# A recurrent mixer's value projection, cut in two around the narrow products of an inverse

## The chip, the cores and the metric

The kernel runs on 1 core of one Trainium2 chip. A core has a matrix engine (TensorE, PE in the rows, with its weight load as PEld), a vector engine (VectorE, DVE), a scalar engine (ScalarE, ACT), GpSimd (POOL) and SyncE (SP), which issues DMA transfers. The engines run side by side and wait for each other on counters. The metric is the device time of one execution in microseconds (us). Before the change it is 2498.44 us, the median of 3 runs (2497.37 to 2499.34).

## The reference

Two blocks follow each other, in float32: a first one of 512 tokens and width 1024 with attention, pooling and two feed-forward parts, and a second one whose even layer is an RWKV-7 mixer over 256 context and 512 latent tokens. The change lies in that mixer. With `h` the 768 tokens of context and latents:

```
u = h @ w_in
r, k0, v, ... = split(u + (shift(u) - u) * mu)          # shift over neighbours: differs for context and latents
step:  sa = s @ kk_t
       s  = s * w_t - sa b_t + v_t k_t                   # one 64x64 state per head
       y_t = s @ r_t
```

There are 12 heads of 64 channels; the scan runs forward and backward, context first.

## The kernel before

The heads are worked in 6 pairs, numbered 0 to 5, of 128 channels. A pair's tokens are cut into 12 chunks of 64 for each of the two directions, 24 units in all. Inside a chunk the recurrence is a triangular system, so a unit's 64x64 matrix has to be inverted; between chunks a state is carried on. For pair `p`, with `q = p + 1` the next one, the order on TensorE is written out by hand:

1. `lora_pe(q)` and `pair_tiles_pe(q)`: the projections of the next pair, 128 channels each over 256 context and 512 latent columns and a depth of 1024 (8 products of 128x256 and 8 of 128x512 to a tile). The tiles are the keys, a gate, the queries and last the values `v{q}`, which go to PSUM banks 6 (context) and 7 (latents) through `tile_pe`.
2. `combine_pe(p)`: the last step of the inverse of pair p. VectorE inverts the 32x32 diagonal blocks (`inverse_head_dve`, `inverse_tail_dve`) and turns them back into `TC` ("inverse back", L2865). TensorE then makes the corner block of each unit in two groups of 48 narrow products (64 rows, 32 columns): the half products (L2887), which ScalarE copies to `ZH` (L2909), and the corners (L2897), which ScalarE copies to `TT` (L2914).
3. `walk_pe(p)`: the 12 steps over the chunks. In a step both directions pass from TensorE to ScalarE and back three times: the right side is copied to `PB` (L3043), the solution to `SC` (L3046), the state to `SC` (L3050).
4. `scores_pe(q)`: the scores and transposes of the next pair.

Pair 5 has no next pair: its part 1 is two gate tiles.

VectorE's order for pair p: masks, the inverse together with the decay sums and the mixed keys of pair q, then `mix_queries_dve(q)`, `mix_values_dve(q)` (which waits for the tile `v{q}`), `operands_dve(q)`, and at last `out_added_dve(p)`, which waits for the walk. In step 1 the walk waits for "mixed v" of pair q, since its output of the backward direction goes to banks 6 and 7.

A weight slab holds two tiles. `v{q}` is the second tile of its slab, so its last product marks "slab used", for which SyncE waits before it loads the slab after next into the same half of the ring (L273).

Of the kernel before, what the change touches and what calls it, by code (L numbers as in the profile page):

```python
# [13 lines left out]
P = 128  # L14
D = 1024
DT = D // P
# [11 lines left out]
RT = 6  # L28
# [118 lines left out]
PE, DVE, ACTE, POOL = "pe_done", "dve_done", "act_done", "pool_done"  # L147
# [1843 lines left out]
LAT, ALL = [(TC, T)], [(0, TC), (TC, T)]  # L1991
# [236 lines left out]
TILES = ["WL", "AL", "FOUR0", "FOUR1", "r0", "k0", "v0", "k1", "GF0", "r1", "GF1", "v1"]  # L2228
# [13 lines left out]
def half(h):  # L2242
    return slice(64 * h, 64 * h + 64)
# [28 lines left out]
    more(ol[:, :-GRID_W], pl[:, GRID_W:], 4).then_inc(*k.says(DVE, "mixed", *event))  # L2272


def tile_pe(k, tile, bank):

    pe, i = k.nc.tensor, TILES.index(tile)
    g = k.slab("ev_in", i // 2)
    wv = k.slab_view("ev_in", i // 2, DT, 2 * P)
    pe.wait_ge(*k.when("slab", g))  # L2280
    for b, (t0, tn) in enumerate(((0, TC), (TC, T))):
        for kk in range(DT):
            mm = pe.matmul(k.ps[:, bank + b, 0:tn], wv[:, kk, (i % 2) * P:(i % 2 + 1) * P], k.H[:, kk, t0:t0 + tn],  # L2283
                           start=(kk == 0), stop=(kk == DT - 1))
    mm.then_inc(*k.says(PE, "tile", tile))
    if i % 2:
        k.mark(PE, "slab used", g)
# [220 lines left out]
def start_tiles_pe(k):  # L2508

    pe = k.nc.tensor  # L2510
    pe.wait_ge(*k.when("four", 0))
    tile_pe(k, "r0", 4)
    lora_pe(k, 0)
    pe.wait_ge(*k.when("rate", 0, 0))
    tile_pe(k, "k0", 2)
    pe.wait_ge(*k.when("decay sigmoid", 0, 1))
    tile_pe(k, "v0", 6)
    channel_dft_pe(k)
    key_squares_pe(k, 0)
    time_dft_pe(k)  # L2520


def pair_tiles_pe(k, q):

    pe = k.nc.tensor
    pe.wait_ge(*k.when("decay sigmoid", q, 0))
    tile_pe(k, f"k{q}", 2)
    pe.wait_ge(*k.when("rate", q, 1))
    tile_pe(k, "GF0" if q == 1 else f"g{q - 2}", 0)
    pe.wait_ge(*k.when("decay sigmoid", q, 1))  # L2530
    tile_pe(k, f"r{q}", 4)
    if q == 1:
        pe.wait_ge(*k.when("four gate", 0))
        tile_pe(k, "GF1", 0)
    else:
        head_variance_pe(k, q - 2)
    key_squares_pe(k, q)
    pe.wait_ge(*k.when("rate", q, 0))
    tile_pe(k, f"v{q}", 6)


def last_tiles_pe(k):
# [54 lines left out]
def key_squares_pe(k, q):  # L2597

    pe = k.nc.tensor
    pe.wait_ge(*k.when("key square", q))  # L2600
    pe.wait_ge(*k.when("mixed", "k", q))
    wide_mm(k, 2, k.r("blk64"), k.KS, "key squares mm", q)
# [276 lines left out]
def combine_pe(k, p):  # L2879

    pe = k.nc.tensor
    back = k.TC[:].rearrange("p (c s) -> p c s", s=SLOTS)
    pe.wait_ge(*k.when("inverse back", p, 1))
    pe.wait_ge(*(k.when("head variance read", p - 1) if p else k.when("four gate", 1)))
    for u in range(NU):
        for h in range(2):
            mm = pe.matmul(k.ps[half(h), u // 16, (u % 16) * 32:(u % 16 + 1) * 32], k.SC[half(h), u, 0, :], back[half(h), :, u], start=True, stop=True)  # L2887
        if u == 15:
            mm.then_inc(*k.says(PE, "half product", p, 0))
    mm.then_inc(*k.says(PE, "half product", p, 1))  # L2890
    pe.wait_ge(*k.when("spread", p, 1))
    pe.wait_ge(*(k.when("key squares", p + 1) if p + 1 < RT else k.when("head gate", p)))
    for u in range(NU):
        if u % 15 == 0:
            pe.wait_ge(*k.when("half product kept", p, u // 15))
        for h in range(2):
            mm = pe.matmul(k.ps[half(h), 2 + u // 16, (u % 16) * 32:(u % 16 + 1) * 32],  # L2897
                           k.ZH[half(h), 32 * u:32 * u + 64], k.TT[half(h), u, 32:64], start=True, stop=True)
        if u == 15:
            mm.then_inc(*k.says(PE, "corner", p, 0))  # L2900
    mm.then_inc(*k.says(PE, "corner", p, 1))
# [195 lines left out]
def head_variance_pe(k, p):  # L3097

    pe = k.nc.tensor
    pe.wait_ge(*k.when("head squares", p))  # L3100
    if p < RT - 1:
        pe.wait_ge(*k.when("head gate", p))
    wide_mm(k, 0, k.r("blk64"), k.SQ, "head variance", p)
# [21 lines left out]
def rwkv_pe(k):  # L3125

    start_tiles_pe(k)
    scores_pe(k, 0)
    for p in range(RT):
        if p:  # L3130
            head_mean_pe(k, p - 1)
        if p + 1 < RT:
            lora_pe(k, p + 1)
            pair_tiles_pe(k, p + 1)
        else:
            last_tiles_pe(k)
        combine_pe(k, p)
        walk_pe(k, p)
        if p + 1 < RT:
            scores_pe(k, p + 1)  # L3140
    last_head_pe(k)
# [873 lines left out]
```

## Time and profile before

| | before |
|---|---|
| median of 3 runs | 2498.44 us |
| lowest, highest | 2497.37, 2499.34 us |
| profiled execution, first to last instruction (span) | 2494.1 us |
| profiled execution's own device time | not given; the median lies 4.3 us above its span |
| TensorE busy | 2334.1 us, 94% |
| VectorE busy | 1659.2 us, 67% |
| mean granted TensorE clock | 0.975 |

A row of a timeline gives the start in us from the span's start, the length in us, then engine, line of the kernel, operation, what is written and read, the tile of the array that is used, the shape and the count. Brackets give the idle time of the engine ahead of the row and who ended it. A float32 product leaves two records, so 48 products read x96. Rows of TensorE overlap, since its products are pipelined; the distance between starts tells what a group takes.

### The profile page before, as it was taken

The numbers are of one execution on the slowest core, as the hardware profiler recorded it, in microseconds if no ns is written. First come the engines' busy times: TensorE is split into PE (matmuls) and PEld (weight loads), VectorE is DVE, ScalarE is ACT, GpSimd is POOL, SyncE is SP. The second block draws the span as 40 slices with busy tenths as digits, with TensorE's granted clock in tenths as the row PEclk, the third lists the DMA queues.
The fourth block names the chain that finished last, engine by engine and source line by source line (L and its number), as shares of the span: only waits on it lengthen the run. The fifth ranks groups of instructions, "written<-read, shape, count | busy, mean of one in ns | idle before, by whom it ended". The sixth has DMA issues, their size and how long they took to land.

```text
span 2494.1 us, 39647 instructions
## 1 busy us (share of the span) xinstructions
PE 2334.1 (94%) x17066; PEld 1693.8 (68%) x17066; DVE 1659.2 (67%) x2800; ACT 640.2 (26%) x1314; POOL 235.9 (9%) x261
## 2 busy tenths in 40 slices
PE   7988889999997999999999999999997999999997
PEld 3675548888884688888756676676675654546973
DVE  3784378798799888879847879779787123232442
ACT  1323331111002311111043354444444212101111
POOL 2000000020541002024400000000000000000000
PEclk9999999999999999999999999999998999999999
DMA  8232135555432233343221101001010212111102
GB/s 329 90 113 76 60 134 169 172 170 181 161 131 89 85 128 126 135 139 132 95 98 70 40 19 35 21 20 37 3 36 19 85 51 84 51 52 66 35 18 101
DMA packets 42224, 227.99 MB, mean 91 GB/s; under 512 B 4737, under 2 KB 4865, under 8 KB 25793
## 3 DMA queue, kind: packets, MB, share of 16 engines
q1 hardware_dynamic: 21456, 140.56, 15.7%
q0 software_dynamic: 20016, 82.79, 9.8%
q8 instruction: 135, 2.21, 0.4%
q10 hardware_dynamic: 576, 2.11, 0.3%
q14 instruction: 41, 0.33, 0.0%
HBM read 219.14 MB, written 6.29 MB: 90 GB/s over the span
## 4 chain that ended last, share of the span: by engine, by line
PE 84%; DVE 11%; ACT 2%; issue 2%; DMA 1%; POOL 0%; SPq 0%; DVEq 0%; ACTq 0%; POOLq 0%
PE ps L683 20%; PE ps L2283 10%; PE ps L905 8%; PE ps L307 7%; PE ps L3383 3%; PE ps L2064 3%; PE ps L1039 3%; PE ps L455 2%; PE ps L1715 2%; PE ps L3572 2%; PE ps L2293 2%; PE ps L2302 2%; PE ps L3003 1%; PE ps L2971 1%; PE ps L2990 1%
## 5 line engine op out<-in xcount | busy, mean ns | idle before, releaser
L2283 PE MATMUL ps<-H,ring 128*128 128x256 f32 (+1 forms) x832 | 271.4, 487 | 5.4 <-ACT LW L2502 2.6
L683 PE MATMUL ps<-right_sums,left_sums 128*128 128x256 f32 x1056 | 242.8, 379 | 2.7 <-DVE left_sums L663 2.7
L2283 PEld LDWEIGHTS ps<-H,ring 128*128 128x128 f32 x832 | 157.4, 190 | 112.9 <-issue 92.8
L683 PEld LDWEIGHTS ps<-right_sums,left_sums 128*128 128x128 f32 x1056 | 200.5, 190 | 30.6 <-DVE left_sums L663 3.5
L307 PE MATMUL ps<-H,ring 128*128 128x512 f32 (+1 forms) x480 | 181.5, 535 | 0.9 <-DVE ls_tmp L3250 0.9
L683 PE MATMUL ps<-H,ring 128*128 128x256 f32 x704 | 164.2, 385 | 12.7 <-ACT H L626 12.7
L905 PE MATMUL ps<-G,ring 128*128 128x256 f32 x704 | 159.8, 379 | 0.0
L683 PEld LDWEIGHTS ps<-H,ring 128*128 128x128 f32 x704 | 134.6, 192 | 35.6 <-issue 12.8
L307 PEld LDWEIGHTS ps<-H,ring 128*128 128x128 f32 x480 | 91.1, 190 | 88.3 <-issue 84.9
L905 PEld LDWEIGHTS ps<-G,ring 128*128 128x128 f32 x704 | 133.8, 190 | 18.2
L377 POOL DMA_DIRECT2D ada_late<-ada_rest x104 | 56.2, 540 | 684.7 <-DVE mod L357 373.5
L750 ACT ACTIVATE C<-U,params_sb 128x512 f32<-128x512 f32 x44 | 35.9, 816 | 314.9 <-DVE U L775 314.9
L683 PE MATMUL ps<-H,left_sums 128*128 128x256 f32 x352 | 86.9, 388 | 0.0
L3383 PE MATMUL ps<-ring,H 128*128 128x256 f32 x384 | 85.9, 379 | 0.0
L2064 PE MATMUL ps<-O,ring 128*128 128x512 f32 (+1 forms) x256 | 83.6, 486 | 0.6 <-DVE H L2007 0.6
L683 PE MATMUL ps<-right_sums,ring 128*128 128x256 f32 x352 | 83.5, 379 | 0.0
L2007 DVE TENSOR_SCALAR H<-ps,scalars 128x512 f32<-128x512 f32 (+1 forms) x24 | 15.3, 661 | 97.7 <-ACT sq_ctx L2024 61.2
L3383 PEld LDWEIGHTS ps<-ring,H 128*128 128x128 f32 x384 | 72.0, 190 | 12.1 <-issue 3.1
L683 PEld LDWEIGHTS ps<-H,left_sums 128*128 128x128 f32 x352 | 68.2, 194 | 10.8 <-ACT H L626 1.4
L350 DVE CUSTOM_DVE_ANT_0 ada_late<-ada_late,c_row,params_sb 128x1024 f32<-128x1024 f32 x56 | 69.9, 1280 | 6.3 <-DMA ada_late<-ada_rest 6.2
L683 PEld LDWEIGHTS ps<-right_sums,ring 128*128 128x128 f32 x352 | 66.9, 190 | 9.1
L2064 PEld LDWEIGHTS ps<-O,ring 128*128 128x128 f32 x256 | 48.5, 190 | 34.0 <-issue 30.6
(593 smaller groups left out, 4704.2 us busy)
## 6 DMA issues: line engine op xcount, KB each, us to landing
ada_late<-ada_rest POOLq DMA_DIRECT2D x104, 512.0 KB, 3.7
ring<-w_up SPq DMA_DIRECT2D x44, 1024.0 KB, 4.8
ring<-w_down SPq DMA_DIRECT2D x16, 1024.0 KB, 4.9
ring<-od_in SPq DMA_DIRECT2D x16, 1024.0 KB, 4.8
ring<-ev_in SPq DMA_DIRECT2D x15, 1024.0 KB, 4.8
ada_early<-ada_rest POOLq DMA_DIRECT2D x24, 512.0 KB, 4.7
ada_first_sb<-ada_first SPq DMA_DIRECT2D x8, 1024.0 KB, 16.3
ring<-ab_in SPq DMA_DIRECT2D x7, 1024.0 KB, 6.4
```

The source lines that it names most:

```text
L307: mm = pe.matmul(k.ps[:, (n % deep) * nb + b, 0:tn], wv[:, kk, a * P:(a + 1) * P], rhs[:, kk, t0:t0 + tn], start=(kk == 0), stop=(kk == kt ...
L350: v.tensor_tensor_reduce(w, w, k.c_row[:], 1.0, bias, ALU.mult, ALU.add, k.MOD[part][:, tile, :])\
L377: g.dma_start(k.late[:, j % LATE, :], k.dram["ada_rest"][j]).then_inc(*k.lands(f"late_in{j % LATE}", "ada in", j))
L455: mm = pe.matmul(k.ps[:, n, :], k.W8[:, kk, n * P:(n + 1) * P], k.H[:, kk, 0:T], start=(kk == 0), stop=(kk == DT - 1))
L683: return pe.matmul(product(k, n, j), lhsT[:, i, :], rhs[:, i, :], start=(i == 0), stop=(i == 3))
L905: mm = pe.matmul(product(k, it, j), left[:, i, :], right[:, i, :], start=(i == 0), stop=(i == ni - 1))
L1039: mm = pe.matmul(k.ps[:, bank, :], wv[:, kk, (i % 2) * P:(i % 2 + 1) * P], k.H[:, kk, 0:T], start=(kk == 0), stop=(kk == DT - 1))
L1715: return pe.matmul(out, wv[:, kk, (n % 2) * P:(n % 2 + 1) * P], rhs, start=start, stop=stop)
L2064: mm = k.nc.tensor.matmul(k.ps[:, 2 * (n % 2) + b, 0:tn], wv[:, kk, (n % 2) * P:(n % 2 + 1) * P], k.O[:, kk, t0:t0 + tn], start=(start and ...
L2283: mm = pe.matmul(k.ps[:, bank + b, 0:tn], wv[:, kk, (i % 2) * P:(i % 2 + 1) * P], k.H[:, kk, t0:t0 + tn], start=(kk == 0), stop=(kk == DT ...
L2293: mm = k.nc.tensor.matmul(k.ps[:, bank + n, 0:tn], lhsT, rhs[:, t0:t0 + tn], start=True, stop=True)
L3383: mm = pe.matmul(k.ps[:, 3 + 4 * (u % 2), 0:256], k.H[:, kk, t * P:(t + 1) * P], wv[:, kk, :], start=(kk == 0), stop=(kk == DT - 1))
```

## The change

The tile `v{q}` is no longer made whole before `combine_pe(p)`. A new function makes one column part of it. The latent part (512 columns) stays where the tile was; the context part (256 columns) is issued in `combine_pe(p)`, between the half products and the corners, and with it the events "tile v" and "slab used". This is done for p = 0 to 4; `v0` and pair 5 are as before. Lines below 2283 move down by 11 or more, so the rows of the changed kernel bear other numbers: `tile_part_pe` is L2281, the half products L2899, the corners L2913.

```diff
+def tile_part_pe(k, tile, bank, b):
+
+    i = TILES.index(tile)
+    wv = k.slab_view("ev_in", i // 2, DT, 2 * P)
+    t0, tn = ALL[b]
+    for kk in range(DT):
+        mm = k.nc.tensor.matmul(k.ps[:, bank + b, 0:tn], wv[:, kk, (i % 2) * P:(i % 2 + 1) * P], k.H[:, kk, t0:t0 + tn],
+                                start=(kk == 0), stop=(kk == DT - 1))
+    return mm
...
     key_squares_pe(k, q)
     pe.wait_ge(*k.when("rate", q, 0))
-    tile_pe(k, f"v{q}", 6)
+    pe.wait_ge(*k.when("slab", k.slab("ev_in", TILES.index(f"v{q}") // 2)))
+    tile_part_pe(k, f"v{q}", 6, 1)
...
     mm.then_inc(*k.says(PE, "half product", p, 1))
+    if p + 1 < RT:
+        tile = f"v{p + 1}"
+        tile_part_pe(k, tile, 6, 0).then_inc(*k.says(PE, "tile", tile))
+        k.mark(PE, "slab used", k.slab("ev_in", TILES.index(tile) // 2))
     pe.wait_ge(*k.when("spread", p, 1))
```

TensorE before, from the last projection of pair 1's stretch to the first products of its walk. `H` holds the tokens, `ring` the weight slab, `SC` the units' matrices, `V_59` the turned values:

```order
L2283 MATMUL ps<-H,ring 128x256 [waits ring_full1,act_done]
L2283 MATMUL ps<-H,ring 128x256 x7
L2283 MATMUL ps<-H,ring 128x512 x8
L2887 MATMUL ps<-TC,SC 64x32 [waits act_done,dve_done]
L2887 MATMUL ps<-TC,SC 64x32 x47
L2897 MATMUL ps<-TT,ZH 64x32 [waits act_done]
L2897 MATMUL ps<-TT,ZH 64x32 x29
L2897 MATMUL ps<-TT,ZH 64x32 [waits act_done]
L2897 MATMUL ps<-TT,ZH 64x32 x17
L2952 MATMUL ps<-V_59,SC 64x64 [waits act_done]
```

The same place of TensorE in the changed kernel:

```order
L2281 MATMUL ps<-H,ring 128x512 [waits ring_full1,act_done]
L2281 MATMUL ps<-H,ring 128x512 x7
L2899 MATMUL ps<-TC,SC 64x32 [waits act_done,dve_done]
L2899 MATMUL ps<-TC,SC 64x32 x47
L2281 MATMUL ps<-H,ring 128x256 x8
L2913 MATMUL ps<-TT,ZH 64x32 [waits act_done]
L2913 MATMUL ps<-TT,ZH 64x32 x29
L2913 MATMUL ps<-TT,ZH 64x32 [waits act_done]
L2913 MATMUL ps<-TT,ZH 64x32 x17
L2968 MATMUL ps<-V_59,SC 64x64 [waits act_done]
```

The eight products of 256 columns stand behind the half products and their wait for VectorE, no longer ahead of them. Nothing else moves, on this engine or another.

## Rows read from the trace of the kernel before

**Rows 1.** The page: busy time, share, instructions; line shares of the last chain.
```profile
PE 2334.1 (94%) x17066; PEld 1693.8 (68%) x17066; DVE 1659.2 (67%) x2800; ACT 640.2 (26%) x1314; POOL 235.9 (9%) x261
...
PE 84%; DVE 11%; ACT 2%; issue 2%; DMA 1%; POOL 0%; SPq 0%; DVEq 0%; ACTq 0%; POOLq 0%
```

**Rows 2.** Timeline of TensorE, pair 1.
```profile
1521.27 10.48 PE L2283 MATMUL ps<-H,ring 128*128 128x256 f32 x32
1531.68 3.00 PE L2887 MATMUL ps<-TC,SC 64*64 64x32 f32 x96
1534.63 2.99 PE L2897 MATMUL ps<-TT,ZH 64*64 64x32 f32 x96
1538.72 0.69 PE L2952 MATMUL ps<-V,SC 64*64 64x64 f32 x8 [1.11 <-ACT TT L2914]
```

**Rows 3.** Timeline of VectorE, pair 1 (queries_values: first queries, then values).
```profile
1526.68 2.46 DVE L2865 STREAM_TRANSPOSE TC<-XT 32x1024 f32<-32x1024 f32 x2
...
1534.00 0.48 DVE L2265 TENSOR_SCALAR queries_values<-ps,MUX 128x256 f32<-128x256 f32 x1
...
1538.83 0.67 DVE L2649 TENSOR_SCALAR F<-A,params_sb,KA 128x768 f32<-128x768 f32 x1
...
1566.44 0.95 DVE L3058 TENSOR_TENSOR O<-O,ps 128x768 f32<-128x768 f32 x1 [9.36 <-PE ps L2945]
```

**Rows 4.** Timelines of TensorE and VectorE, pair 0, then pair 4.
```profile
1432.11 3.00 PE L2887 MATMUL ps<-TC,SC 64*64 64x32 f32 x96
...
1419.88 2.46 DVE L2865 STREAM_TRANSPOSE TC<-XT 32x1024 f32<-32x1024 f32 x2
...
1831.89 3.00 PE L2887 MATMUL ps<-TC,SC 64*64 64x32 f32 x96
...
1826.90 2.46 DVE L2865 STREAM_TRANSPOSE TC<-XT 32x1024 f32<-32x1024 f32 x2
```

**Rows 5.** Timeline of TensorE: a wide product between narrow ones, and one among wide.
```profile
1577.45 1.56 PE L2293 MATMUL ps<-KS,rw_consts_sb 128*128 128x512 f32 x4
1578.94 0.33 PE L2690 MATMUL ps<-AR,A 64*64 64x128 f32 x2
...
1519.98 1.45 PE L2293 MATMUL ps<-KS,rw_consts_sb 128*128 128x512 f32 x4
```

**Rows 6.** Windows of TensorE, pair 1: us, PE busy (x), granted clock, DMA.
```profile
1531.70:1537.60 5.90, 5.90 (x193) 1.00 0.54 181
1538.30:1538.70 0.40, 0.00 (x0) 0.50 0.00 0
1538.70:1541.20 2.50, 2.20 (x40) 0.50 0.01 3
1545.10:1549.10 4.00, 3.81 (x136) 1.00 0.01 4
```

**Rows 7.** The same of pair 2, its walk's first step.
```profile
1638.50:1640.50 2.00, 1.51 (x40) 1.00 0.00 0
```

**Rows 8.** The same of pair 5: both narrow groups, then the walk.
```profile
1917.40:1927.90 10.50, 10.45 (x192) 0.50 0.01 3
1934.20:1938.00 3.80, 3.68 (x126) 1.00 0.02 4
```

**Rows 9.** Timeline of ScalarE: the copies that begin walk steps, pair 1, then pair 2.
```profile
1541.91 0.43 ACT L3043 COPY PB<-ps 128x64 f32<-128x64 f32 x2 [0.47 <-PE ps L2990]
1544.99 0.43 ACT L3043 COPY PB<-ps 128x64 f32<-128x64 f32 x2 [0.50 <-PE ps L2990]
...
1562.44 0.34 ACT L3043 COPY PB<-ps 128x64 f32<-128x64 f32 x2 [0.31 <-PE ps L2990]
1564.61 0.34 ACT L3043 COPY PB<-ps 128x64 f32<-128x64 f32 x2 [0.31 <-PE ps L2990]
...
1641.25 0.43 ACT L3043 COPY PB<-ps 128x64 f32<-128x64 f32 x2 [0.46 <-PE ps L2990]
...
1664.88 0.34 ACT L3043 COPY PB<-ps 128x64 f32<-128x64 f32 x2 [0.31 <-PE ps L2990]
```

## Prediction

> **What bounds the kernel now.** I read the page first: TensorE is busy for 94% of the span and 84% of the chain that ended last runs over it [rows 1]. Moving its work costs or gives nothing by itself; only a wait, a product's start-up or the clock can. So I went to the timeline of the stretch. In pair 1 the value tile starts at 1521.27, the half products at 1531.68, the corners at 1534.63, each group on the heels of the one before; the only idle time is 1.11 us ahead of the walk, for ScalarE's copies of the corners (1538.72) [rows 2]. In particular the corners do not wait for the half products' copies: there is no bracket at L2897. A product put between the two groups hides no wait there.
>
> VectorE's timeline tells how near it is. Its turned inverse is done at 1526.68 + 2.46 = 1529.14, and the half products, which need it, start 2.54 us later [rows 3]. That is all the slack the value tile gives VectorE.
>
> The clock rows come last. TensorE runs at 1.00 (2.4 GHz) through both narrow groups of pair 1, falls to 0.50 (1.2 GHz) in the gap behind the corners and is back at 1545.1, after 6.8 us [rows 6]. In pair 2 it holds until the walk's first step is nearly over [rows 7]. Pairs 0, 3 and 4 lie between these. In pair 5 both groups run 10.5 us without a break at 0.50 and do not raise it; the walk's later steps do [rows 8].
>
> **The change part by part.**
>
> Products. None is added or removed; 8 of 256 columns move, in five places. The whole tile takes 1531.68 - 1521.27 = 10.41 us for 768 columns, so the latent part 6.94 and the context part 3.47 us [rows 2].
>
> Wait for the inverse. In pair 1 TensorE now reaches the half products at 1521.27 + 6.94 = 1528.21, and the inverse is there at 1529.14: 0.93 us idle. The tile's 3.47 us covered VectorE with 2.54 to spare; now 0.93 of it stick out. Pair 4: 1831.89 - 3.47 = 1828.42 against 1826.90 + 2.46 = 1829.36, so 0.94; pairs 2 and 3 give 0.92 and 0.93 in the same way. In pair 0 the inverse is done at 1422.34 and TensorE comes at 1432.11 - 3.47 = 1428.64: no wait [rows 3, 4]. Behind the waiting product stand the context part, the corners and the walk, so all of it is on the path. Sum 3.7 us. It can't be less than 0 nor, by the same rows, much above 4.
>
> Start-up. The context part is a wide block with narrow ones on either side. The trace has such a block elsewhere: L2293 starts at 1577.45 and the next narrow product at 1578.94, 1.49 us; among wide products the same two take 1521.27 - 1519.98 = 1.29 us [rows 2, 5]. I take the difference, 0.20 us, five times: 1.0 us. The ends are 0 (weights loaded ahead in full) and, from the same rows, twice that if each of the context part's two sides costs as much: 2.0 us. The Trainium skill (TensorE: Matmul & The Clock Gate, section "Architectural detail") says that this engine can pull a weight load ahead of running matmuls. By that the start-up would be near 0 and the sum 1.0 us lower; the row shows that it isn't hidden wholly, and the row decides.
>
> Value mixing on VectorE. "Tile v" comes later. In pair 1 the half products start at 1529.17, the context part ends at about 1529.17 + 2.95 + 3.47 + 0.20 = 1535.8, and the mixing takes 1538.83 - 1534.00 = 4.83 us: done at 1540.6 instead of 1538.8 [rows 2, 3]. The walk starts 1.1 us later, at 1539.8, and asks for it in its second step, which before began 3.19 us behind its start (1541.91) [rows 2, 9]: 1543.0. So 2.4 us are left (2.0 if that step runs at 1.00), nothing is lost. The operands behind it end 1.8 us later (pair 0: about 3), under VectorE's idle 9.36 us before the walk's end [rows 3]. Were that cover gone, the scores of the next pair would start later by as much.
>
> Slab load. "Slab used" comes some 4 us later and with it the load. The queue holds nothing urgent behind it: the slab is read in the next pair, tens of us on. Nothing.
>
> Copies of the half products. They now have 3.5 us of cover, and waited for nobody before: nothing.
>
> Clock. What precedes the fall in every pair is the end of the corners, the gap and the walk's sparse first step: 40 records in 2.0 to 2.5 us, against 136 in 4.0 later [rows 6, 7]. All of this stands behind the corners, and its order is untouched. The wide block comes ahead of the corners, at a time when the clock still holds in every pair. I take 0: one low spell of the same length in each pair. Bounds: with the clock at 1.00 throughout, a walk would last from its start 1641.25 - 1638.5 = 2.75 us for the first step plus ten steps of 1564.61 - 1562.44 = 2.17, 24.45 in all; pair 1 takes 1564.61 - 1538.72 = 25.89 and pair 2 1664.88 - 1638.5 = 26.4 [rows 2, 7, 9]. All five together, read in the same way, take 130.4, so the gain could reach 130.4 - 5 x 24.45 = 8.2 us. On the other side a step at 0.50 takes 1544.99 - 1541.91 = 3.08 [rows 9]; 6.8 us of low clock wholly inside such steps lose 6.8 x 0.91 / 3.08 = 2.0 each, 10.0 in five: 1.8 us more than now.
>
> Sum: 3.7 + 1.0 + 0 = 4.7 us. The profiled execution's span goes from 2494.1 to 2498.8; around it lie 4.3 us up to the median of the runs, which I leave: 2503.1 us.
>
> **The rivals.**
>
> The clock stays up. For it: the stretch without wide work is cut, from two groups, gap and first step to one group, gap and first step. The sum is 4.7 - 8.2 = -3.5: 2494.9 us. [...] Against it: the groups are at 1.00 already, and in pair 2 the last 2 us before the fall are all walk. I give it 0.18; in a quarter of it the gain passes 5 us.
>
> No wait and no start-up. The tile's halves are re-laid but VectorE finishes in time or the chain absorbs it: 0 to 1 us, 2498.9. Against it: four pairs agree within 0.02 us on the 0.93. Chance 0.12.
>
> The low spell slides into the walk. The sparse stretch starts 3.7 us closer to the walk than before, so the fall may come where pair 2 has it, behind the first step, and be paid in dense steps. Price 1.8, sum 6.5: 2504.9 us. It decides if most falls come more than 1 us behind the walk's start. For it: pair 2 has it already; against: pairs 1 and 4 have it ahead of the walk. Chance 0.15.
>
> **How the numbers follow.** About 0.2%, 5 us, is what a measurement of this kernel can tell from no change. My forecast has 0.55; its own range is 2501 to 2505, and 0.17 of it lies above 2503.4. Slower: 0.17 + 0.14 = 0.31. Faster: 0.05. Same: 0.64. The range runs from 2494.5, which takes in most of the clock rival, to 2505.5.
>
> **What would show it.** Right: a bracket of some 0.9 us from VectorE's `TC` ahead of the half products in pairs 1 to 4 and none in pair 0; about 3.7 us between the end of the half products and the corners; a granted clock of 0.50 for some 6.8 us around each walk's start. Wrong: a first walk step and its followers at 1.00 in most pairs; a start of the half products less than 0.3 us behind the latent part; a wait of the walk for VectorE's mixed values; or a second low spell between the two groups, which I leave out since the clock holds there through 6 us of narrow products.

## The result, and the profile after

| | before | after |
|---|---|---|
| median | 2497.87 us (2494.85 to 2499.34, 5 runs) | 2507.95 us (2504.07 to 2511.28, 5 runs) |
| ratio | 1 | 1.0045, 95% interval 1.0033 to 1.0058 |
| span of the profiled execution | 2494.1 us | 2509.9 us |
| mean granted clock | 0.975 | 0.970 |

The kernel became slower by about 10 us, 0.45%, twice what was forecast and outside the range. The second time it was timed, the ratio was 1.0036 (1.0022 to 1.0049).

The chain that ended last, on the profile's page, says where the path now runs: 18% of it lies on VectorE, where it was 11% [rows 1].

```profile
PE 77%; DVE 18%; issue 2%; ACT 2%; DMA 1%; POOL 0%; SPq 0%; DVEq 0%; ACTq 0%; POOLq 0%
```

TensorE's timeline of pair 1 in the changed kernel (L2899 the half products, L2281 the context part, L2913 the corners) answers to [rows 2]:

```profile
1528.76 3.03 PE L2899 MATMUL ps<-TC,SC 64*64 64x32 f32 x96 [0.90 <-DVE TC L2877]
1531.72 5.32 PE L2281 MATMUL ps<-H,ring 128*128 128x256 f32 x16
1536.97 2.99 PE L2913 MATMUL ps<-TT,ZH 64*64 64x32 f32 x96
1541.07 0.45 PE L2968 MATMUL ps<-V,SC 64*64 64x64 f32 x8 [1.11 <-ACT TT L2930]
```

and that of pair 3:

```profile
1735.09 3.00 PE L2899 MATMUL ps<-TC,SC 64*64 64x32 f32 x96 [0.90 <-DVE TC L2877]
1738.02 3.72 PE L2281 MATMUL ps<-H,ring 128*128 128x256 f32 x16
1741.67 2.99 PE L2913 MATMUL ps<-TT,ZH 64*64 64x32 f32 x96
```

Both have the bracket of 0.90 us; pair 0 has none:

```profile
1427.77 3.00 PE L2899 MATMUL ps<-TC,SC 64*64 64x32 f32 x96
1430.69 3.72 PE L2281 MATMUL ps<-H,ring 128*128 128x256 f32 x16
```

But the context part takes 1536.97 - 1531.72 = 5.25 us in pair 1 and 1741.67 - 1738.02 = 3.65 us in pair 3. The windows of pair 1 tell why (columns as in [rows 6]):

```profile
1528.80:1531.50 2.70, 2.70 (x94) 1.00 0.00 0
1531.60:1534.90 3.30, 3.30 (x14) 0.50 0.02 5
1535.00:1536.90 1.90, 1.90 (x10) 1.00 0.00 0
1537.00:1540.00 3.00, 2.96 (x97) 1.00 0.63 199
1541.00:1541.70 0.70, 0.45 (x8) 1.00 0.12 47
1541.80:1544.30 2.50, 2.19 (x44) 0.50 0.01 3
1548.70:1552.70 4.00, 3.81 (x140) 1.00 0.01 4
```

Most of the context part runs at 0.50. That spell is new; the one at the walk's start is still there, and falls 0.7 us behind the walk's first product, where pair 1 of before had it ahead [rows 6]. VectorE's mixed values were not late. Their mixing starts at 1537.08, behind 3.42 us of idle time, and is over when the next operation starts at 1541.91, which is before the walk's second step.

```profile
1537.08 0.48 DVE L2265 TENSOR_SCALAR queries_values<-ps,MUX 128x256 f32<-128x256 f32 x1 [3.42 <-PE ps L2281]
...
1541.91 0.67 DVE L2661 TENSOR_SCALAR F<-A,params_sb,KA 128x768 f32<-128x768 f32 x1
```

Single executions of either kernel scatter: the five of the table over 4.5 and 7.2 us, larger sets of later runs over up to 10 us (28 runs of before) and 13 us (7 of the changed kernel). So three profiles of each were taken. The means of three, in us:

| stretch | before | after | difference |
|---|---|---|---|
| up to the first of pair 1's projections | 1374.5 | 1374.8 | +0.3 |
| pairs 1 to 4, inverse ready to corners' start, without low clock | 4 x 5.49 | 4 x 6.64 | +4.6 |
| pair 0, half products' start to corners' start, without the 3.47 of the context part | 2.94 | 3.11 | +0.2 |
| low clock in the context parts | 0 | 3.2, 3.3, 4.8 | +3.8 |
| walks 0 to 4, first copy to last | 129.0 (127.8 to 129.8) | 131.4 (130.8 to 131.7) | +2.4 |
| pair 5's walk | 26.0 | 26.6 | +0.6 |
| rest of the mixer | | | +0.8 |
| from pair 5's sums to the end | 538.7 (538.0 to 540.1) | 540.0 (538.0 to 541.7) | +1.3 |
| span | 2493.5 | 2507.5 | +14.0 |

The timed medians differ by 10; the three profiles of each are a small draw from the scatter. They are also unevenly drawn: two of the three of before, but one of the three of the changed kernel, were taken on another chip, beside runs of before with a median of 2495.96 us instead of 2498.58. So the difference of the spans is no better a measure than that of the medians.

### The profile page after: what moved, and what is told of

It reads as the page before. It is cut to its first block, busy times and chain, and to the rows that moved or that the text cites. A ratio compares the mean times of both kernels' runs of the same rounds, so it can differ in the third digit from the quotient of the medians.

```text
span 2509.9 us, 39647 instructions
## 1 busy us (share of the span) xinstructions
PE 2344.5 (93%) x17066; PEld 1699.0 (68%) x17066; DVE 1655.9 (66%) x2800; ACT 639.9 (25%) x1314; POOL 235.8 (9%) x261
## 4 chain that ended last, share of the span: by engine, by line
PE 77%; DVE 18%; issue 2%; ACT 2%; DMA 1%; POOL 0%; SPq 0%; DVEq 0%; ACTq 0%; POOLq 0%
PE ps L683 20%; PE ps L905 7%; PE ps L307 7%; PE ps L3399 3%; PE ps L2064 3%; PE ps L2294 3%; PE ps L1039 3%; PE ps L455 2%; PE ps L1715 2%; PE ps L3588 2%; DVE tmp L2871 2%; DVE XT L2872 2%; PE ps L2313 2%; PE ps L2987 1%; PE ps L3019 1%
## 5 line engine op out<-in xcount | busy, mean ns | idle before, releaser
L2294 PE MATMUL ps<-H,ring 128*128 128x256 f32 (+1 forms) x672 | 219.0, 487 | 5.4 <-ACT LW L2513 2.6
L2294 PEld LDWEIGHTS ps<-H,ring 128*128 128x128 f32 x672 | 127.0, 190 | 93.8 <-issue 76.1
L683 PEld LDWEIGHTS ps<-H,ring 128*128 128x128 f32 x704 | 134.6, 192 | 35.5 <-issue 12.8
L307 PEld LDWEIGHTS ps<-H,ring 128*128 128x128 f32 x480 | 91.1, 190 | 88.3 <-issue 84.9
```

The costliest lines, as they stand in the source:

```text
L307: mm = pe.matmul(k.ps[:, (n % deep) * nb + b, 0:tn], wv[:, kk, a * P:(a + 1) * P], rhs[:, kk, t0:t0 + tn], start=(kk == 0), stop=(kk == kt ...
L683: return pe.matmul(product(k, n, j), lhsT[:, i, :], rhs[:, i, :], start=(i == 0), stop=(i == 3))
```

## The experiments

**The changed kernel again, twice.** No edit.

> The changed kernel once more, for a second profile of the same program. If the spell of 0.50 between the two narrow groups depends on when the wait falls, it stands in another number of the pairs 1 to 4 than two, while the distance from TC's end to the corners is 6.6 us in pairs without it and some 8.3 us in pairs with it. If it belongs to pairs 1 and 2 for a reason in the program, it stands there again. Time 2505 to 2510 us.

> The changed kernel, unchanged, for a third profile. Wait 0.9 us in each of pairs 1 to 4 and start-up 0.2 us; 0 to 2 of the four context parts with a spell of 0.50, at 1.6 to 3.3 us each. The sum of the five walks within 1 us of those of the kernel before, if the spells at the walk's start are as many and as long as there.

Measured: 2508.36 us (2500.07 to 2513.41, 7 runs) for the first; one run of 2506.37 for the second. In the first profile pair 1 alone has the spell between the groups, 6.8 us long, and its corners start 9.85 us behind the half products where 6.58 is the rule. In the second, pairs 2, 3 and 4 have one, pair 1 none:

```profile
1634.60:1637.80 3.20, 3.20 (x13) 0.50 0.02 5
1736.90:1740.20 3.30, 3.30 (x19) 0.50 0.02 5
1839.40:1842.70 3.30, 3.30 (x26) 0.50 0.02 5
```

So it belongs to no one pair. With those of the first profile, 6 of the 12 context parts of pairs 1 to 4 have it; a short one (3.4 us) costs 1.6 us and a long one (6.8 us) 3.3. Pair 0 never has it. The expectation of 0 to 2 in a profile was missed by one. That the walks' sum stays within 1 us of before was missed too: 130.8 against a mean of 129.0 (127.8 to 129.8).

**The kernel before again, twice.** No edit.

> The kernel before, unchanged, for a second profile. If what the changed kernel's profile loses behind pair 5 (3.7 us) and in pair 5 (2.2 us) depends on when low spells fall and not on the change, this profile differs from the first one of the same program by 1 to 4 us in the same stretches: 539 to 542 us from pair 5's sums to the end, instead of 538.1. If it belongs to the change, 538.1 again.

> The kernel before, unchanged, for a third profile; as for the second. The sum of the five walks, first copy to last, between 128.5 and 131.5 us.

Measured: spans 2492.9 and 2493.4; from pair 5's sums to the end 540.1 and 538.0. The same program thus has both of the values that were to be told apart, and the changed kernel's three read 541.7, 540.3 and 538.0. The loss behind pair 5 in its first profile lies within what the kernel before shows, but for 1.6 us. The sums of the five walks are 127.8 and 129.4, the first below the expected range, since in pairs 2, 3 and 4 of that profile the spell lasted 3.4 us and not 6.8.

**The wait filled.**

```diff
+    if 0 < p < RT - 1:
+        spare_pe(k, 6, 2)
     pe.wait_ge(*k.when("inverse back", p, 1))
```

`spare_pe(k, b, n)`, here and below, issues n extra products of 128x256 like those of the context part into bank b; nothing reads their results.

> The changed kernel, with two more wide products (128x256, result not used) ahead of the half products in pairs 1 to 4, so that TensorE works through the 0.9 us in which it waited for the inverse. Idle theory (the low spell between the two narrow groups comes from the wait together with the narrow group behind it): no granted clock of 0.50 between the latent part and the corners in any pair, distance from TC's end to the corners 6.6 us in all four pairs, total some 3 us under the changed kernel, 2503 to 2505 us. Order theory (a wide block between two narrow groups upsets the clock by itself): a spell of 0.50 in one or more context parts still, distance 8.3 us there, total 2507 or more.

Measured: 2503.61 us (11 runs), ratio 1.0020 (1.0011 to 1.0029). TensorE's timeline of its pair 1, L2894 being the two products:

```profile
1530.67 1.03 PE L2894 MATMUL ps<-H,consts_sb 128*128 128x256 f32 x4
1531.75 3.00 PE L2907 MATMUL ps<-TC,SC 64*64 64x32 f32 x96
1534.68 3.72 PE L2281 MATMUL ps<-H,ring 128*128 128x256 f32 x16
1538.33 2.99 PE L2921 MATMUL ps<-TT,ZH 64*64 64x32 f32 x96
```

and its windows:

```profile
1528.00:1531.90 3.90, 3.85 (x17) 1.00 0.00 0
1532.00:1535.50 3.50, 3.50 (x99) 1.00 0.00 0
1535.60:1538.60 3.00, 3.00 (x23) 1.00 0.02 5
```

The half products still start when the inverse comes, the corners 6.58 us later in all five pairs, and the clock is 1.00 through every context part. What the wait costs is still paid in full; what goes is the low clock, as the first theory of the expectation has it. One profile with no spell in four context parts could be luck where half of them have one, so all the profiles of this section count: of the context parts with 0.9 us of idle time ahead of the half products, 7 of 16 have the spell (three profiles of the changed kernel and `after_gap_filled` below), and of those without idle time, with two or eight products between the groups, 0 of 15. So the new spell goes with the idle time ahead of the narrow group; the wide block between narrow ones does not bring it by itself.

**Only two products between the groups.** `tile_part_pe` gets an argument for the part of the depth that it makes.

```diff
     tile_part_pe(k, f"v{q}", 6, 1)
+    tile_part_pe(k, f"v{q}", 6, 0, range(6))
...
-        tile_part_pe(k, tile, 6, 0).then_inc(*k.says(PE, "tile", tile))
+        tile_part_pe(k, tile, 6, 0, range(6, DT)).then_inc(*k.says(PE, "tile", tile))
```

> The changed kernel with only the last 2 of the 8 context products between the narrow groups, 6 ahead of them. They take 0.87 us of VectorE's 2.54 us of slack, so no wait. Idle theory: no wait, no spell between the groups, start-up of 0.2 us in five pairs, +1 us on the kernel before, 2499 us. Order theory: spells between the groups still, 2502 us or more. If the context part's cost is the start-up alone and larger than 0.2 us, the corners begin more than 3.2 us plus 0.87 behind the half products.

Measured: 2500.75 us (11 runs), ratio 1.0003 (0.9995 to 1.0012). No wait (the inverse is 1.66 us early), no spell between the groups:

```profile
1532.44 3.00 PE L2900 MATMUL ps<-TC,SC 64*64 64x32 f32 x96
1535.36 1.13 PE L2281 MATMUL ps<-H,ring 128*128 128x256 f32 x4
1536.42 2.99 PE L2914 MATMUL ps<-TT,ZH 64*64 64x32 f32 x96
```

The corners start 3.98 us behind the half products, 2.94 + 0.87 + 0.17: the start-up is 0.17 us whether two products stand there or eight. The time is 1.6 us above that of before, which the interval of the ratio does not tell from 0. Nothing is gained, since nothing waited between the groups.

**Pair 0 alone.** In the other pairs the context part goes back ahead of the half products.

```diff
+    if q > 1:
+        tile = f"v{q}"
+        tile_part_pe(k, tile, 6, 0).then_inc(*k.says(PE, "tile", tile))
+        k.mark(PE, "slab used", k.slab("ev_in", TILES.index(tile) // 2))
...
-    if p + 1 < RT:
+    if p == 0:
```

> The change for pair 0 alone, where the inverse is long done when TensorE arrives. Idle theory: +0.2 us of start-up, no wait, no spell between the groups, the spell at the walk's start as before: 2498 us, within 1 us of the kernel before. Order theory: a spell in pair 0's context part or a longer walk, +1.5 us or more in this pair.

Measured: 2498.29 us (11 runs), ratio 0.9996 (0.9988 to 1.0005). Half products at 1427.97 straight behind the latent part, corners 6.58 us later, clock 1.00 in between. Where VectorE is early, the move costs nothing that the medians can show.

**The gap ahead of the walk filled, in the kernel before.**

```diff
     mm.then_inc(*k.says(PE, "corner", p, 1))
+    if p + 1 < RT:
+        spare_pe(k, 0, 2)
```

> The kernel before, with two more wide products (128x256, result not used) between the corners and the walk in pairs 0 to 4, in the 1.11 us in which TensorE waited for ScalarE's copies. Theory of the gap (the low spell at the walk's start comes from the end of the narrow group, the gap and the sparse first step together): clock 1.00 through the walk's start, first copy to last 24.1 us instead of 25.9, gain near 7 us less some 0.5 for start-up, 2491 to 2492 us. Rival (the narrow groups or the first step alone let the clock fall): low spells stay, 2498 to 2499 us.

Measured: 2491.20 us (6 runs), ratio 0.9968 (0.9956 to 0.9979). Timeline of its pair 1 (L2882 the two products) and its windows:

```profile
1534.63 2.99 PE L2903 MATMUL ps<-TT,ZH 64*64 64x32 f32 x96
1537.55 1.13 PE L2882 MATMUL ps<-H,consts_sb 128*128 128x256 f32 x4
1538.72 0.45 PE L2960 MATMUL ps<-V,SC 64*64 64x64 f32 x8
```

```profile
1537.00:1538.80 1.80, 1.75 (x27) 1.00 0.00 0
1538.90:1541.40 2.50, 1.78 (x52) 1.00 0.01 3
1541.40:1545.00 3.60, 3.40 (x118) 1.00 0.02 5
```

The walk starts when it did (4.09 us behind the corners' start) and runs at 1.00; the five walks take 122.7 us where three profiles of before have 127.8 to 129.8. There is no low spell from pair 0's walk to pair 4's. 0.87 us of wide work in this gap does what 3.47 us between the groups did not. The walks account for 6.3 us (122.7 against a mean of 129.0) of the 8 on the medians; where the rest lies isn't settled. Nor is it whether the products had to be wide: no run fills the gap with narrow ones.

**The same in the changed kernel.** The edit is the same.

> The changed kernel with two wide products (128x256, result not used) between the corners and the walk in pairs 0 to 4. If wait and low spells are separate costs: walks of 24.4 us in pairs 0 to 4 at a clock of 1.00, 7 to 8 us under the changed kernel, 2500 us; the wait of 0.9 us and spells between the narrow groups as in the changed kernel. If the wide block ahead of the corners had in some way taken over the gap's part, the gain is under 3 us.

Measured: 2499.04 us (11 runs), ratio 0.9999 (0.9991 to 1.0008). The walks take 24.35 to 25.6 us, and one pair, 3, has the spell between the groups:

```profile
1729.40:1736.00 6.60, 6.60 (x41) 0.50 0.01 2
1736.20:1740.00 3.80, 3.80 (x101) 1.00 0.46 153
```

The two costs stand apart: this kernel gains 9 us on the changed one, and stays 8 us above the kernel before with its gap filled.

**The gap filled with real work.**

```diff
-    tile_pe(k, f"v{q}", 6)
+    pe.wait_ge(*k.when("slab", k.slab("ev_in", TILES.index(f"v{q}") // 2)))
+    tile_part_pe(k, f"v{q}", 6, 1, range(DT))
+    tile_part_pe(k, f"v{q}", 6, 0, range(DT - 2))
...
     mm.then_inc(*k.says(PE, "corner", p, 1))
+    if p + 1 < RT:
+        tile = f"v{p + 1}"
+        tile_part_pe(k, tile, 6, 0, range(DT - 2, DT)).then_inc(*k.says(PE, "tile", tile))
+        k.mark(PE, "slab used", k.slab("ev_in", TILES.index(tile) // 2))
```

> The kernel before with the last 2 of the 8 context products of the value tile between the corners and the walk in pairs 0 to 4: the gap filled with real work. TensorE reaches the half products 0.87 us earlier and has 1.7 us to spare against the inverse. Walk at 1.00 as with the gap filled, 24.4 us, but the mixed values come later: they start with the tile at the corners' end plus 0.9 and take 4.8 us, some 0.8 us after the walk's second step asks for them. Net 2490 to 2492 us. Rival (the wait for the mixed values is longer, or lets the clock fall): 2495 us or more.

Measured: 2498.35 us (11 runs), ratio 1.0001 (0.9993 to 1.0010): the rival was right. TensorE's waits over the mixer list five of 1.1 us for the mixed values inside the walk:

```profile
PE ps L2950 <- DVE queries_values L2264: 5.5, 5, 1.1
```

Two of its walks also have a low spell (pairs 0 and 4), which begins 4.7 and 5.0 us into the walk, near the end of that wait: the filled gap did not protect these two from the next one. The walks take 25.7 to 27.7 us and 134.0 in all, 11.3 more than with the gap filled by spare products. The step with the wait makes up 7.7 of them: it takes 3.66 us in three pairs and 4.07 in two, where it takes 2.29 there. The expectation had priced this wait at 0.8 us a pair.

**Pair 5's wait filled too.** The gap is filled in pairs 0 to 4 as above (not in 6, as the expectation says), and in pair 5:

```diff
+    if p == RT - 1:
+        pe.wait_ge(*k.when("head variance read", p - 1))
+        spare_pe(k, 0, 18)
     pe.wait_ge(*k.when("inverse back", p, 1))
```

> The kernel before with the gap filled as before in all 6 pairs, and with 18 wide products (128x256, result not used) in pair 5, where TensorE waits 8.8 us for the inverse. Theory: pair 5's two groups run at 1.00, 2.9 us each instead of 5.1, ScalarE's copies begin 2 us sooner behind them, and the walk takes 24.4 us instead of 25.5 to 27.7: 5 to 7 us under the kernel with pairs 0 to 4 filled, 2485 us. Rival (the clock does not depend on the wait in pair 5): no less than 2490 us.

Measured: 2488.72 us (5 runs), ratio 0.9954 (0.9942 to 0.9966). Pair 5's groups take 2.94 us each and the walk starts 4.09 us behind the corners' start, 5.14 and 6.16 before. But a low spell fell at 1921.3, 1 us into the walk behind the unfilled gap, and the walk took 27.2 us. The time is 2.5 us under the kernel with gaps filled in pairs 0 to 4 alone, where 5 to 7 were expected.

**All six gaps, and 19 products in pair 5.**

> The kernel before with two wide products in the gap ahead of the walk in all 6 pairs (the kernel named all_filled has them in pairs 0 to 4 only, although its expectation says 6) and 19 in pair 5's wait for the inverse. Theory of the gap: pair 5's walk too runs at 1.00 and takes 24.4 us where all_filled's profile has 27.2; 2 to 3 us under all_filled, 2486 us. Rival: its low spell comes from something else than the gap and stays; 2488.7 us.

The gap is filled in pairs 0 to 5, and 19 products stand in pair 5's wait. Measured: 2485.92 us (2479.51 to 2487.42, 5 runs), ratio to the runs of before beside it (2495.96 us) 0.9954 (0.9941 to 0.9968). TensorE's timeline and windows of its pair 5:

```profile
1910.70 3.00 PE L2896 MATMUL ps<-TC,SC 64*64 64x32 f32 x96 [0.66 <-DVE TC L2865]
1913.65 2.99 PE L2906 MATMUL ps<-TT,ZH 64*64 64x32 f32 x96
1916.57 1.13 PE L2882 MATMUL ps<-H,consts_sb 128*128 128x256 f32 x4
1917.74 0.45 PE L2962 MATMUL ps<-V,SC 64*64 64x64 f32 x8
```

```profile
1912.00:1918.00 6.00, 5.96 (x168) 1.00 0.01 3
1919.00:1925.00 6.00, 5.33 (x176) 1.00 0.01 3
```

The walk takes 24.35 us at 1.00, from the inverse to the sums 33.1 us instead of 38.7 to 39.5. This version beats the kernel before by 10 us and the changed kernel by some 20; by its ratio it can't be told from `all_filled`.

## Why the prediction was wrong

**The wait** was right to 0.05 us: 0.88 to 0.90 in each of pairs 1 to 4 against 0.93, none in pair 0. So was its place on the path, and the rival without a wait fell with it. On the path it costs a little more than the idle time, 0.98 us a pair: from the inverse to the corners it is 6.64 us instead of 5.49, and 0.17 of that is start-up. The half products start 0.05 us behind the inverse, which the sum left out.

**The start-up** was right: 0.17 us against 0.20, between the ends 0 and 2.0 for five. The row of another wide product between narrow ones [rows 5] was the right one to take it from.

**Value mixing, slab load, copies** cost nothing, as said: none of TensorE's waits over the mixer in the three profiles of the changed kernel is for the mixed values of the next pair, for a slab or for `ZH`. In pair 1 the mixed values came 3.1 us later than before (1541.9 against 1538.8), the low clock included, and still in time.

These terms, 4.7 us in the forecast, measured 4.8 in the profiles.

**The clock** is the step that failed, in two places. First, the sum took 0 for it, and the last sentence left out "a second low spell between the two groups", "since the clock holds there through 6 us of narrow products". In the kernel before it held there with wide products right ahead of them. The changed kernel puts 0.9 us of idle time there, which the forecast itself had worked out, and did not carry over into the clock's term. With idle time and narrow group in a row the clock fell in 6 of 12 context parts, 2.2 to 2.8 us behind the start of the half products, and a spell costs 1.6 to 3.3 us: 3.8 us an execution in the profiles. Filling the same wait with wide products took it away, and 4.3 us with it on the medians (2507.95 to 2503.61).

Second, the spell at the walk's start. That it would stay was right, and the clock rival fell with it: no profile of the changed kernel has a walk without one. That it would cost the same was not. In the changed kernel's first profile it falls 0.4 to 1.0 us behind the walk's first product in all five pairs, and lasts 6.8 us. In all three it falls 0.1 to 2.6 us behind and lasts 3.4 us in 1 of 15 walks; in the three of before it falls from 0.5 us ahead to 2.6 us behind, and lasts 3.4 in 4 of 15. The difference, 2.4 us, is about the 1.8 that the third rival named, with a chance of 0.15; it came on top of the first. The forecast also names the walk's sparse first step among what precedes the fall in every pair. In pairs 1 and 4 of its own profile the fall came 0.5 and 0.4 us ahead of that step, so there the step had no part in it.

Sum of the two: 4.8 + 3.8 + 2.4 = 11.0, against a measured 10. How much of the 2.4 belongs to the change and how much to three draws from a scatter of 2 us isn't settled: with the wait filled the one profile has 128.7, inside the range of before, so that some of that run's 4.3 us may come from here; with two products between the groups it is 130.5. Nor is it settled whether the stretches behind pair 5, 1.3 us more in the mean, have any part; their ranges overlap.

**The numbers around it.** I took the 4.3 us between span and median for what lies around an execution. The later runs list both: 2511.16 against 2509.9, so it is 1.3 us, and the profiled execution of before was itself 3 us faster than the median. The forecast is not changed by it, since the difference was added to the median; but one profile stands for one draw.

**The upper end** of the range, 2505.5, had room for the later fall at the walk's start (2504.9) and not for the spell between the groups. That one had neither a price nor a chance; at its measured 3.8 us it takes the forecast to 2503.1 + 3.8 = 2506.9 and out of the range by itself.

## What to carry to other kernels

A block of work that covers a neighbour's latency can be moved only as far as the slack in the wait's own row allows: here 2.54 us. Work of 0.87 us could be moved without a new wait, and work of 3.47 us could not. When a sum finds a new wait, put it into the clock's account too: ask what stands next to it, and whether sparse work follows. And where the clock falls in a sparse stretch, look for idle time that borders it, and fill that: 1.1 us of it was enough here to matter. Wide work beside busy narrow work, with the gap left open, bought nothing: all 15 walks of the changed kernel's profiles still had their low spell.

## What the runs showed of the hardware

- Two spare products of 0.87 us in a gap of 1.11 us kept the granted clock at 1.00 through all 21 walks behind them (four kernels, one profile each), and saved 8 us on the medians in the kernel before (2499.19 to 2491.20). With the last two products of the value tile there instead, and so 1.1 us of idle time in the walk's second step, 2 of 5 walks had a low spell. A few of the 21 still took up to 25.6 us instead of 24.35. In the longest, one step takes 2.98 us instead of 2.17, with 0.6 us of idle time for which the profile shows no cause.
- Idle time of 0.9 us ahead of 2.94 us of narrow products was enough for the clock to fall in 7 of 16 cases; without it the clock held in 15 of 15. In all 16 a wide block stood behind the narrow one. Pair 5 of `all_filled` and of `six_filled`, with 1.11 and 0.66 us of idle time ahead of two narrow groups in a row, held the clock through both. Which cases fall differs between executions of one program.
- A dense group of 48 narrow products takes 2.94 us at 1.00 and 5.14 at 0.50, and ten microseconds of them did not raise the clock [rows 8]. The spells that the wide context part and the walk's steps ended lasted 3.4 or 6.8 us.
- The start-up of a wide block between narrow ones, 0.17 us, is the same for two products and for eight.
